# The last groups of v's rows go round the buffers of v and of u

### Which function is being tuned?

```python
def peer(x, w_pq, sub_keys, u_tab, v_tab):
    ...
    def block(xb):                                   # 128 tokens
        ...
        eidx = jnp.take_along_axis(cidx, j, axis=-1).reshape(PEER_BLOCK, PEER_HEADS * PEER_TOPK)
        gate = jax.nn.softmax(best, axis=-1).reshape(PEER_BLOCK, PEER_HEADS * PEER_TOPK)
        u = u_tab[eidx]
        a = jax.nn.gelu(jnp.einsum('td,tkd->tk', xb, u).astype(jnp.float32), approximate=False) * gate
        return jnp.einsum('tk,tkd->td', a.astype(xb.dtype), v_tab[eidx])
```

### What was edited?

Every v group up to the last prompt tile's 12th keeps its place among the two groups of v's buffers. From there on the groups go in turn through four places: v's two, then u's two. The first group that goes into each of u's places waits until all products with u are done; later ones wait until the group four before them has been used. The groups in u's places have two semaphores of their own. A semaphore used at the start of the program is kept to the end, so that its number is not given out again.

```diff
+        v_late = sems("v_late0 v_late1", 0)
+        LATE = (LAST - 1) * SPAN + 12
+        v_places = [(vb[u], v_loaded[u]) for u in range(RING_V)] + [(ub[u], v_late[u]) for u in range(RING_U)]
+        v_place = lambda n: n % RING_V if n < LATE else (n - LATE) % len(v_places)
+        v_uses = lambda n: sum(v_place(k) == v_place(n) for k in range(n + 1))
...
-                            if n >= RING_V:
+                            if LATE + RING_V <= n < LATE + RING_V + RING_U:
+                                pool.wait_ge(own.dotted, LAST * SPAN + U_TURNS(LAST))
+                            elif n >= LATE + RING_V:
+                                pool.wait_ge(own.v_used, n - len(v_places) + 1)
+                            elif n >= RING_V:
                                 pool.wait_ge(own.v_used, n - RING_V + 1)
+                            rows, loaded = v_places[v_place(n)]
                             for e in range(G):
                                 token = e * NS + j if t < LAST else e * 8 + j
-                                pool.indirect_dma_start(vb[n % RING_V][e][:, :], None, a.peer_v,
+                                pool.indirect_dma_start(rows[e][:, :], None, a.peer_v,
                                                         bass.IndirectOffsetOnAxis(ap=eidT[t % 2][:, token:token + 1], axis=0)
-                                                        ).then_inc(v_loaded[n % RING_V], 16)
+                                                        ).then_inc(loaded, 16)
...
-                            pe.wait_ge(v_loaded[n % RING_V], FULL * (n // RING_V + 1))
+                            rows, loaded = v_places[v_place(n)]
+                            pe.wait_ge(loaded, FULL * v_uses(n))
                             for c in range(2):
                                 for e in range(4):
-                                    mm = pe.matmul(acc[c][e * NS:(e + 1) * NS, :], Z[:, e, j, :], vb[n % RING_V][e][:, c * 512:(c + 1) * 512],
+                                    mm = pe.matmul(acc[c][e * NS:(e + 1) * NS, :], Z[:, e, j, :], rows[e][:, c * 512:(c + 1) * 512],
                                                    start=(j == 0), stop=(j == V_TURNS(t) - 1))
                             mm.then_inc(own.v_used, 1)
...
-        with nc.semaphore("ident_loaded") as ident_loaded, nc.Block() as block:
+        ident_loaded = whole.enter_context(nc.semaphore("ident_loaded"))
+        with nc.Block() as block:
```

### Where does the old version spend its time?

The page is one execution under the profiler, slowest core; times in us unless marked ns, Lnnn a source line. Parts: engine busy times, 40 slices in busy tenths (PEclk is TensorE's granted clock), DMA queues, the critical chain, the costliest instruction groups (busy, mean ns, idle before and its releaser), DMA issues.

```text
span 5542.8 us, 51752 instructions
## 1 busy us (share of the span) xinstructions
PE 3407.9 (61%) x16116; PEld 1643.2 (30%) x16116; DVE 2501.3 (45%) x5969; ACT 585.8 (11%) x1534; POOL 2110.7 (38%) x2221
## 2 busy tenths in 40 slices
PE   3699657989598839867746666566532363333334
PEld 2355336867343413322212222222200141000000
DVE  1011233434311158765556565565575653556510
ACT  1000122222100100000001211211100010000000
POOL 0000100000000014566555555555565654677754
PEclk6899875589799869988868787777765556656676
DMA  5721441200422349999999999999899999999997
GB/s 199 259 80 57 165 141 48 66 25 24 124 64 77 111 157 329 335 413 409 381 396 381 369 384 371 366 376 379 310 411 378 405 410 416 408 405 409 398 331 269
DMA packets 648295, 1529.05 MB, mean 276 GB/s; under 512 B 71130, under 2 KB 334778, under 8 KB 645931
## 3 DMA queue, kind: packets, MB, share of 16 engines
q0 software_dynamic: 305664, 1110.68, 51.6%
q1 hardware_dynamic: 276314, 302.99, 16.6%
q10 hardware_dynamic: 66096, 112.76, 6.0%
HBM read 1461.91 MB, written 112.96 MB: 284 GB/s over the span
## 4 chain that ended last, share of the span: by engine, by line
DMA 19%; DVE 16%; PE 12%; POOL 9%; issue 6%; SPq 2%; ACT 1%; ACTq 0%; DVEq 0%; POOLq 0%
DMA peer_ub<-in_peer_u,peer_eid 11%; DVE peer_ub L2609 11%; PE peer_acc L2730 6%; POOL peer_ub L2496 5%; DMA peer_vb<-in_peer_v,peer_eidT 4%; POOL peer_vb L2510 4%; PE peer_bank L1235 2%; SPq L1543 1%; DMA scores_scratch<-peer_arena 1%; PE peer_ptu L1268 1%; DMA peer_arena<-in_cache_dil 1%; PE peer_psc L1250 1%; DVE peer_ix L2530 1%; DMA peer_arena<-in_w_out 1%; PE peer_bank L2124 1%
## 5 line engine op out<-in xcount | busy, mean ns | idle before, releaser
L2609 DVE CUSTOM_DVE_ANT_0 peer_ub<-peer_ub,peer_xp 128x1024 f32<-128x1024 f32 x1056 | 1225.9, 1217 | 661.9 <-DMA peer_ub<-in_peer_u,peer_eid 619.5
L2730 PE MATMUL peer_acc<-peer_vb,peer_Z 128*32 128x512 f32 x4224 | 829.5, 927 | 1003.0 <-DMA peer_vb<-in_peer_v,peer_eidT 998.5
L2496 POOL DMA_INDIRECT peer_ub<-in_peer_u,peer_eid x1024 | 994.5, 971 | 987.3 <-DVE peer_act_in L2609 665.8
L2510 POOL DMA_INDIRECT peer_vb<-in_peer_v,peer_eidT x1056 | 1024.6, 970 | 500.7 <-issue 294.2
L2730 PEld LDWEIGHTS peer_acc<-peer_vb,peer_Z 128*32 128x32 f32 x4224 | 149.4, 147 | 1517.6 <-DMA peer_vb<-in_peer_v,peer_eidT 1143.4
L267 PE MATMUL proj_acc<-proj_w,xT 128*128 128x436 f32 x1152 | 427.5, 534 | 98.1 <-DMA proj_w<-in_w_in 96.0
L1235 PE MATMUL peer_bank<-ident,peer_arena 128*128 128x128 f32 x1024 | 215.2, 318 | 214.2 <-DVE peer_arena L1420 164.8
L2514 POOL MEMSET peer_Z<- 128x4096 f32 x1 | 3.5, 3511 | 831.8 <-POOLq L88 831.8
L267 PEld LDWEIGHTS proj_acc<-proj_w,xT 128*128 128x128 f32 x1152 | 220.5, 192 | 304.7 <-issue 300.5
L487 POOL TENSOR_TENSOR lat_ytmp<-lat_y,lat_ytab 128x192 f32<-128x192 f32 x36 | 21.2, 590 | 690.7 <-DMA lat_ytab<-in_rope_dil 688.5
L286 DVE COPY proj_o<-proj_acc 128x436 f32<-128x436 f32 x72 | 44.0, 612 | 482.3 <-PE proj_acc L267 482.3
(11 more groups left out here) (441 smaller groups left out, 4445.3 us busy)
## 6 DMA issues: line engine op xcount, KB each, us to landing
peer_arena<-in_cache_mla ACTq DMA_DIRECT2D x256, 144.0 KB
peer_arena<-in_cache_mla SPq DMA_DIRECT2D x256, 144.0 KB
out<-in_cache_dil ACTq DMA_DIRECT2D x8, 4088.0 KB, 87.9
peer_arena<-in_w_in SPq DMA_DIRECT2D x48, 512.0 KB, 8.9
peer_arena<-in_cache_dil SPq DMA_DIRECT2D x144, 128.0 KB, 17.8
peer_vb<-in_peer_v,peer_eidT POOLq DMA_INDIRECT x1056
peer_ub<-in_peer_u,peer_eid POOLq DMA_INDIRECT x1024
peer_arena<-in_w_peer_q SPq DMA_DIRECT2D x32, 512.0 KB, 16.9
```

The source lines that it names most:

```text
L2496: pool.indirect_dma_start(ub[n % RING_U][e][:, :], None, a.peer_u, bass.IndirectOffsetOnAxis(ap=at, axis=0)).then_inc(u_loaded[n % RING_U] ...
L2510: pool.indirect_dma_start(vb[n % RING_V][e][:, :], None, a.peer_v, bass.IndirectOffsetOnAxis(ap=eidT[t % 2][:, token:token + 1], axis=0)). ...
L2609: ins = dve.tensor_tensor_reduce(out=ub[n % RING_U][e][:, :], in0=ub[n % RING_U][e][:, :], in1=xp[:, :], scale=1.0, scalar=0.0, op0=ALU.mu ...
L2730: mm = pe.matmul(acc[c][e * NS:(e + 1) * NS, :], Z[:, e, j, :], vb[n % RING_V][e][:, c * 512:(c + 1) * 512], start=(j == 0), stop=(j == V_ ...
```

### How long did it take before?

| what | value |
|---|---|
| time, median of 3 runs | 5547.68 us (5517.72 to 5553.17) |
| profiled execution, time and span | 5544.38 us, span 5542.8 us |
| granted TensorE clock, mean | 0.757 |
| GpSimd: issue of v's DMAs (L2510) | 1056 x 970 ns |
| GpSimd: issue of u's DMAs (L2496) | 1024 x 971 ns |
| VectorE: products with u (L2609) | 1056 x 1217 ns |
| TensorE: sums over v (L2730) | 4224 matmuls, busy 829.5 us |
| read from HBM | 1461.91 MB |

### What happened to the run time?

The kernel now needs 0.79% less time.

| what | before | after |
|---|---|---|
| time, median of 9 runs | 5550.11 us (5517.72 to 5553.17) | 5503.02 us (5490.88 to 5506.40) |
| ratio | | 0.9921, 95% interval 0.9906 to 0.9937 |
| profiled execution: time, span | 5544.38 us, 5542.8 us | 5501.84 us, 5500.2 us |
| from the issue of the 27th v group from the end to the end of TensorE's sums | 5336.29 to 5533.34: 197.05 us | 5340.69 to 5490.78: 150.09 us |

The kernel is faster by 0.8%: 47.1 us between the medians. The last line of the table is the stretch on which the change acts, the last 27 groups of v; it is 47.0 us shorter. The two profiled spans differ by 42.6 us only, because the profiled execution of the changed kernel came to this stretch 4.40 us later.

What follows compares the result with a forecast made beforehand. A round trip (issue, landing, matmuls), not bandwidth, was taken to bound the last v groups. With 27 groups in 138 us plus 3 to 5 for landings, the last matmuls start 48 to 52 us sooner: 5498 us, range 5479 to 5514.

Steps and rivals of the forecast that it cites:

- What bounded the kernel before: Last v groups, two places: a round trip of issue, landing and 3.54 us of matmuls, not bandwidth; two groups take 13.63 us.
- The pace after: Last 27 v groups: 5.12 us a group at 410 GB/s, with GpSimd's issue at 5.0 us and TensorE under 3.7.
- Four places: After u's last rows: up to four v groups under way, as in the stretch with u and v.
- 27 groups at 5.12 us, 138 us, with 3 to 5 us for the first and last landing: Last v groups: the last matmuls start near 5478 in place of 5529.70, 48 to 52 us sooner.
- The turn to the samples' sums: Where TensorE waits for its coefficients: covered by the two further groups under way; no separate size given.

### Why was the prediction right, and where 3 us went?

A place here is one group of four buffers for rows of v, and the stretch is the last 27 groups of v, from the first one's issue to the end of TensorE's sums. The prediction was 5498 us, 49.7 us under the 5547.68 known then, with 0.72 for a change within 1%. Measured were 5503.02 us, 47.1 us under 5550.11. The forecast of direction, size and cause held.

- **What bounded the kernel before: right.** The claim was that two places for v make GpSimd wait for landing and matmuls, and that this round trip, not the bandwidth, sets the pace after u's last rows. Two kernels show it from both sides. With the places left at two and only half of TensorE's sums done, the stretch took 175.26 us in place of 197.05, and the DMA engines moved 344 to 345 GB/s in place of 290 to 302, so fetching v alone was not what held them there. With the same half of the sums left out of the changed kernel, it took 148.82 in place of 150.09 us. **The main cause of the gain is that GpSimd no longer waits for TensorE to free a place: 56.3 us of such waits in the stretch before, 0.8 after, and the stretch is 47.0 us shorter.** The Trainium skill points the same way in "Perfetto Trace Analysis", Optimization Strategy: a gap that repeats on an engine that should be saturated can mean that there are too few buffers for the next tile. This trace agrees: in the kernel before GpSimd stood 3.1 to 4.9 us before every second group.
- **Not all of the wait became gain.** GpSimd began to issue the last group 130.03 us after the first, in place of 183.99 before (rows below): 54.0 us sooner. But the last group's matmuls began 17.0 us after that in place of 9.4, as the rows came at 5.12 us a group behind an issue of 4.97, and some later still. That takes back 7.6 us, and the last matmuls, 3.07 us in place of 3.64, add 0.6 that the prediction had not counted.
- **The pace after: right.** The forecast was 5.12 us a group, the rate that u and v had together (410 GB/s), with GpSimd just under it at 5.0. Measured were 5.12 us between groups at 408 to 409 GB/s, and 4.97 us of issue. Where a group's rows were halved, the pace fell to GpSimd's issue, 5.01 us, and no further.
- **Four places: more than needed.** The prediction counted on up to four groups under way. With three the stretch took 150.07 us, with four 150.09. In the kernel before a place was taken again after 13.63 us (4.96 of issue, 4.81 to landing, 3.54 of matmuls, 0.32 of hand-over, by the earlier trace rows). Over three places that is 4.5 us a group, already under the 5.12 of the transfer; over two it is 6.8, near the 7.06 that a group took before.
- **The term that was mis-sized: 27 groups at 5.12 us, 138 us, with 3 to 5 us for the first and last landing.** That made 141 to 143 us from the first issue to the start of the last matmuls, and the measured time is 5340.69 to 5487.71, 147.0 us. The first group took 9.62 us from issue to matmuls, and 26 more at 5.12 make 133.1: together 142.7, as forecast. The other 4.3 us are a few groups that landed late: 6.41 us after the one before for one early group, 7.38 and 5.52 for the samples' third and fourth, and 5.54 for the second of the 27. So the last matmuls began 46.4 us sooner, counted from the first issue, where 48 to 52 were forecast.
- **The turn to the samples' sums: half right.** The claim was that the groups under way cover it. The sums did go on without a gap: the samples' first group came 5.21 us after the prompt's last. But the turn also stores a result tile and loads residuals, and two groups later the rows came late.

GpSimd's first DMA of the last group, before and after:

```profile
5520.28 0.94 POOL L2510 DMA_INDIRECT peer_vb<-in_peer_v,peer_eidT  x1 [3.85 <-PE peer_acc L2730]
```

```profile
5470.72 0.94 POOL L2522 DMA_INDIRECT peer_ub<-in_peer_v,peer_eidT  x1 [0.51 <-PE peer_acc L2743]
```

The changed kernel's timeline and window at the turn to the samples:

```profile
5444.19 3.49 PE L2743 MATMUL peer_acc<-peer_ub,peer_Z 128*32 128x512 f32 x16 [3.20 <-DMA peer_ub<-in_peer_v,peer_eidT]
...
5449.40 1.92 PE L2743 MATMUL peer_acc<-peer_vb,peer_Z 128*32 128x512 f32 x16 [1.55 <-DMA peer_vb<-in_peer_v,peer_eidT]
...
5453.29 1.33 SPq L2472 DMA_DIRECT2D peer_h<-h_scratch  x4
...
5454.40 3.50 PE L2743 MATMUL peer_acc<-peer_vb,peer_Z 128*32 128x512 f32 x16 [3.08 <-DMA peer_vb<-in_peer_v,peer_eidT]
5454.66 0.37 SPq L2479 DMA_DIRECT2D out<-peer_y  x1
...
5461.78 3.23 PE L2743 MATMUL peer_acc<-peer_ub,peer_Z 128*32 128x512 f32 x16 [3.88 <-DMA peer_ub<-in_peer_v,peer_eidT]
```

```profile
5455.00:5460.00 5.00, 2.90 (x16) 0.39 (x8) 0.00 (x0) 0.00 (x0) 3.78 (x5) 0.74 1.05 292
```

Right after SyncE's loads and its store the DMA engines stay busy (1.05) but move 292 GB/s for 5 us. The samples' third group is as late in the kernels with three places (7.36 us after the second) and with half of the sums (8.21). With the last groups' rows halved in the changed kernel the same loads and store go out from 5446.23 to 5447.97, and there the DMA engines had room for them:

```profile
5450.00:5455.00 5.00, 2.32 (x20) 0.29 (x16) 0.00 (x0) 0.00 (x0) 3.78 (x5) 0.54 0.96 351
```

They moved 351 GB/s in this window, where they had moved 201 to 210, and the samples' third group came 5.47 us after the second. That fits the store and the loads as the reason, but no kernel without them was run, so it is not shown. The one early late group (6.41 us, and 6.10 and 6.15 us in the kernels with three places and with half of the sums) has no such neighbour in the trace and stays open; with half rows no group came more than 5.59 us after the one before.

Where the 47.0 us come from, by the starts of TensorE's groups: the 18 steps to the prompt's last group took 125.2 us before and 93.9 after, the 8 steps of the samples 58.4 and 43.5, and the first landing and the last matmuls give 0.7. So the gain goes with the number of groups, and is not one of the turn alone.

### What carries over to other kernels?

Where a stream's partner ends and the rate drops with the queue's engine waiting for a consumer, count the places: the round trip of one buffer over the time that one group costs the tightest engine is the number needed (here 13.63 over 5.12 us, 2.7, so three), and the partner's idle buffers are a source of them. Find the gain's end before building: the next limits here were 5.12 us of transfer and 4.97 us of issue a group, so a place beyond the third brought nothing. Read a change of under 1% from the stretch that it touches, when the rest of the program scatters by as much.

### What did the runs show of the hardware?

- GpSimd's time for an indirect DMA of 128 rows did not go with the bytes: 1.24 us from one to the next with rows of 4 KB, 1.25 with 2 KB. Whether the number of rows or that of DMAs sets it was not tried.
- One core moved 408 to 410 GB/s from HBM into its buffers for over 50 us on end. The Trainium skill's "DMA: Bandwidth & Descriptors", Bandwidth, gives 425 GB/s for a transfer of 16 MB with one core at work, and about 358 GB/s for each core when both cores of an HBM domain stream. This kernel ran on one core, and its 408 to 410 GB/s lie between the two, nearer to the former.
- With half of the sums left out of the changed kernel (8 matmuls a group) TensorE was granted 0.50, the level of 1.2 GHz, all through 5350 to 5450 us; with all of them (16 a group) it was granted 0.78 and 0.83 in the two windows of 50 us, so it went between this level and that of 2.4 GHz. That did not reach the time, as the groups came every 5.12 us in both.
